# Stick-breaking attention on eight cores: keys and values in natural block order, two suffix passes a block in place of three

## The chip, the cores and the metric

One Trainium2 chip, all 8 of its NeuronCores, one program on each. Two cores share one of the four prompt streams. The metric is the device time in microseconds of the slowest core.

## What is computed

Two layers of a streaming encoder for 4 prompts of 2048 tokens and 32 running streams of 16 new tokens each. Layer 0 projects the normalised input into forgetting-attention heads and stick-breaking heads, runs both mixers, gates and projects; layer 1 is a gated MLP with a spatial mix. The change concerns the stick-breaking heads of layer 0, on the prompts:

```python
def sb_core(q, k, v, qpos, kpos):
    z = jnp.einsum('bqhd,bkhd->bhqk', q, k).astype(jnp.float32) * ATTN_SCALE
    before = kpos[None, :] < qpos[:, None]
    log_stay = jnp.where(before, jax.nn.log_sigmoid(-z), 0.0)
    after = lax.cumsum(log_stay, axis=3, reverse=True) - log_stay
    a = jnp.where(before, jnp.exp(jax.nn.log_sigmoid(z) + after), 0.0)
    return jnp.einsum('bhqk,bkhd->bqhd', a.astype(v.dtype), v)
```

With sp = softplus(z), the weight of a key is exp(z - sp - the sum of sp over all later keys of that query). So each block of 128 keys needs the sum over the later keys of its own block and the sum over all later blocks.

## The kernel before

**Who has what.** The two cores of a stream each take 8 of its 16 blocks of 128 query tokens (`OWN`, line 19) and project keys and values for all 16. A core's keys lie in its buffers as 8 own blocks and then 8 other blocks: `KT` (keys turned, two heads, columns by token), `Vg` (values, by block). Pair `pp` is own block `pp` (z = 0) and other block `pp` (z = 1). Which of the two comes first in the stream differs from core to core and from pair to pair, and all cores run one program; so constants that each core loads (`cst_b`, `cst_h`: masks and factors of 1 or 0) decide it.

**Stages.** Layer 0 goes through 8 groups of two heads (`GROUPS`): four of stick-breaking (g = 0 to 3), four of forgetting attention. `PLAN[g]` is the written order of a group's events, walked by every engine in its own `..._window` function. Each group has 28 steps: per head 12 prompt steps (pairs 7 down to 0 for query columns 512 to 1023, then 3 down to 0 for columns 0 to 511) and two stream steps. While one group's attention runs, the projections of the next group and the gates of this one run between its steps as tiles: `K` (keys of other blocks), `O` (own keys, by token, also an output), `X` (transposes own keys to `KT`), `V`, `Q`, and the gates `G`. The tiles of group 0 run in the start, `PLAN[-1]`, between the normalisation and transposition of the 17 token blocks. A tile's matmuls (lines 769, 776, 751) go to banks 0 to 2 in turn; VectorE copies it out (`dve_tile`, lines 788 to 809), and ScalarE, after VectorE, makes the output copy of own key and value tiles (line 860), from which a store goes out. TensorE takes a bank again three tiles later, once those copies are done.

**A step** s, in TensorE's order: `Z` scores of s (line 1010, and a mask of 128 columns on the diagonal, 1013), `V` values of s - 2 (line 1130), `C` suffix of s - 1 (`pe_suffix_sb`, lines 1091 to 1098), then tiles. ScalarE makes exp(z) of s (line 1031), after `C` the weights of s - 1 (line 1111, which read the bank that the suffix passes added to) and then softplus of s (line 1045). The scores of s + 1 wait for the weights of s - 1. GpSimd keeps the running sum of sp over all pairs done (`pool_sum_sb`): one add of the step's two sp blocks (line 1066; 1063 in the first step of a half) and one with the running sum so far (line 1070). Both are for the next step.

**The suffix step** adds to the score bank of each of the pair's blocks three products with sp: a triangular matrix of -1 times the block's own sp (line 1091), a full matrix of -1 times the running sum of the pairs before (1096), and a full matrix of -1 or 0, by which block comes first, times the other block's sp (1098). Six matmuls a step; in a half's first step four, as there is no running sum. `lo` is the first query column that the pair's own block reaches, `lo1` that of the pair before: on the diagonal the first 128 columns have no running sum.

GpSimd's queue also issues the weight slabs (line 460) and the cached keys and values (lines 900, 908), in the order of `pool_window`: an add at event `Z`, the cached values at a stream step's `V`, a slab behind the last tile that used its buffer.

Of the kernel before, what the change touches and what calls it, by code (L numbers as in the profile page):

```python
# [17 lines left out]
OWN = {0: [0, 3, 4, 7, 8, 11, 12, 15], 1: [1, 2, 5, 6, 9, 10, 13, 14]}  # L18
# [8 lines left out]
(B_ID, B_ONES, B_SEL, B_MLE, B_SAME, B_NLE, B_NLT, B_NEV, B_NOD, B_NBDLE, B_NBDLT) = range(11)  # L27
(H_SLI, H_ONES, H_EV, H_OD) = range(4)
(C_TRILE, C_ONES, C_EV, C_OD, C_SL, C_BDTRI, C_ID) = range(7)
NBC, NHC, NFC = 11, 4, 7  # L30
# [49 lines left out]
NSB = 4  # L80
# [163 lines left out]
SUM1_NO = {}  # L244
# [8 lines left out]
sum_, sum1_, last_ = 0, 0, None  # L253
for g_ in range(NSB):
    for s_, (k_, hh_, b_, pp_) in enumerate(STEPS[1]):
# [3 lines left out]
        if pp_ > 0:  # L259
            sum_ += 1  # L260
            if pp_ < (7 if b_ else 3):
                sum1_ += 1
        SUM_NO[g_, s_] = sum_
        SUM1_NO[g_, s_] = sum1_
# [25 lines left out]
FOX_HALVES = [(g_, hh_, base_) for g_ in range(NSB, 8) for hh_ in range(2) for base_ in (512, 0)]  # L290
KEY_TILE = {(g_, i_): T_ for T_, (k_, g_, a_, i_) in enumerate(TILE) if k_ == "O"}


def build_program():
# [17 lines left out]
    gT_in = din("gT", [128, 48])  # L312
# [23 lines left out]
    with st:  # L336
# [31 lines left out]

        def bank_bf(i):
            return banks[i][:, :].bitcast(BF16)  # L370
# [10 lines left out]
        def not_other_first(pp):  # L381
            return cst_b[:, (B_NOD, B_NEV)[pp % 2], :]

        def minus_own_first(pp):
            return cst_h[:, (H_EV, H_OD)[pp % 2], :]

        def minus_other_first(pp):
            return cst_h[:, (H_OD, H_EV)[pp % 2], :]

        gT = main.take([128, 48], F32)  # L390
# [27 lines left out]
        rowf = rC.take([128, 32], F32)  # L418
        rowg = rC.take([128, 32], F32)
# [7 lines left out]
        Srun = [rC.take([128, 512], F16) for _ in range(2)]  # L427
        rsum = view_at(sums_off, [128, 4], F32)
        mixq = view_at(sums_off + 2048, [128, 4, 128], BF16)
# [248 lines left out]
        def pe_forget(pe, part):  # L678
# [13 lines left out]
            for other in range(2):  # L692
                oo = o[:, 64 * other:64 * other + 64].rearrange("p (a b h) -> p a b h", a=4, b=2)
                lf = logf[:, 8 * (1 - other):8 * (1 - other) + 8, :].rearrange("p (a b) h -> p a b h", b=2)
                for par in range(2):
                    ins = pe.matmul(out=oo[:, :, par, :], lhsT=E_f[par if other else 1 - par], rhs=lf[:, :, par, :],
                                    start=False, stop=(other == 1 and par == 1))
# [1515 lines left out]
```

## Time and profile before

| | us |
|---|---|
| median of 3 runs | 2301.86 (2300.78 to 2302.91) |
| the profiled execution, its own time | 2301.05 |
| its span, on core 6, the slowest | 2299.5 |
| spans of the 8 cores | 2290.2 to 2299.5 |
| TensorE busy | 2208.4 |
| ScalarE, VectorE, GpSimd busy | 779.3, 633.1, 436.9 |
| start, up to the first scores | 0 to 147 |
| stick-breaking groups | 147 to 725 |

The profile is one execution on the slowest core. "Busy" is the union of an engine's instructions; a matmul's listed duration reaches past the start of the next, so the price of one is the distance between starts. The granted clock is given as a share of full speed. A releaser is what ended an idle time.

### The profile page before, as it was taken

How to read it: one execution, taken by the hardware profiler on the slowest of the kernel's cores; microseconds unless marked ns; L12 is line 12 of the kernel's file. 1: busy time of each engine (PE TensorE's matmuls, PEld its weight loads, DVE VectorE, ACT ScalarE, POOL GpSimd, SP SyncE). 2: the span in 40 equal slices, each digit the busy share in tenths (PEclk: the TensorE clock that was granted, in tenths of full speed). 3: DMA queues.
4: the chain of work that ended last, by engine and by line, in shares of the span. 5: the costliest groups of instructions: out<-in, count | busy, mean ns of one | idle time of the engine just before them, and what ended most of it. 6: DMA issues, size and time to landing. Idle time of an engine off the chain costs nothing.

```text
span 2299.5 us, 49423 instructions; the slowest of 8 cores (2290.2 to 2299.5 us)
## 1 busy us (share of the span) xinstructions
PE 2208.4 (96%) x17341; PEld 1549.1 (67%) x17452; DVE 633.1 (28%) x1324; ACT 779.3 (34%) x2189; POOL 436.9 (19%) x603
## 2 busy tenths in 40 slices
PE   5799999999999999999799999999999999999998
PEld 4666767667677777777544788886666666655564
DVE  4641111111112444444534200033312221211114
ACT  4426555555554434343611344441000000001111
POOL 1022323323231111110110011142233233210000
PEclk9899999999999999999899999999999999999999
DMA  9844434434344655547983343436644544446354
GB/s 229 215 76 66 83 68 85 76 64 82 70 85 80 116 91 97 107 82 130 150 210 138 83 79 59 72 57 98 98 77 77 95 75 78 72 75 142 71 117 156
DMA packets 107384, 228.85 MB, mean 100 GB/s; under 512 B 16784, under 2 KB 42000, under 8 KB 101392
## 3 DMA queue, kind: packets, MB, share of 16 engines
q0 software_dynamic: 63936, 142.63, 38.6%
q1 hardware_dynamic: 40176, 80.66, 11.3%
q8 instruction: 155, 2.54, 0.5%
q10 hardware_dynamic: 3040, 2.39, 0.3%
q14 instruction: 77, 0.63, 0.1%
HBM read 331.48 MB, written 36.77 MB: 160 GB/s over the span
## 4 chain that ended last, share of the span: by engine, by line
PE 92%; DMA 3%; issue 2%; ACT 2%; DVE 1%; ACTq 0%; POOL 0%; DVEq 0%; POOLq 0%; SPq 0%
PE bank L1803 21%; PE bank L776 16%; PE bank L769 13%; PE bank L1739 11%; PE bank L2021 11%; PE bank L1525 5%; PE bank L1091 1%; DMA arena<-w_in 1%; PE bank L1281 1%; PE bank L1098 1%; PE bank L1010 1%; PE bank L1130 1%; DMA o_sv<-arena 1%; PE bank L1096 1%; PE bank L1201 1%
## 5 line engine op out<-in xcount | busy, mean ns | idle before, releaser
L776 PE MATMUL bank<-arena 128*128 128x256 bf16 (+2 forms) x3840 | 454.8, 276 | 24.0 <-ACT arena L860 12.1
L1803 PE MATMUL bank<-arena 128*128 128x368 bf16 (+1 forms) x3072 | 477.6, 317 | 0.0
L776 PEld LDWEIGHTS bank<-arena 128*128 128x128 bf16 (+1 forms) x3840 | 377.2, 100 | 86.4 <-issue 29.7
L1803 PEld LDWEIGHTS bank<-arena 128*128 128x128 bf16 x3072 | 297.9, 98 | 169.4 <-issue 0.2
L769 PE MATMUL bank<-arena 128*128 128x368 bf16 (+3 forms) x1764 | 303.1, 325 | 2.8 <-issue 1.9
L1739 PE MATMUL bank<-arena 128*128 128x256 bf16 (+1 forms) x2304 | 255.2, 273 | 1.5 <-DVE arena L1570 1.5
L2021 PE MATMUL bank<-arena 128*128 128x448 bf16 (+5 forms) x1440 | 250.5, 337 | 0.0
L1739 PEld LDWEIGHTS bank<-arena 128*128 128x128 bf16 (+1 forms) x2304 | 226.1, 99 | 30.3 <-issue 7.0
L769 PEld LDWEIGHTS bank<-arena 128*128 128x128 bf16 x1792 | 164.0, 98 | 119.6 <-issue 1.2
L2021 PEld LDWEIGHTS bank<-arena 128*128 128x128 bf16 (+1 forms) x1440 | 142.1, 99 | 108.2 <-issue 3.0
L460 POOL DMA_DIRECT2D arena<-w_in x192 | 104.4, 560 | 568.9 <-PE bank L1739 312.5
L1836 ACT ACTIVATE arena<-bank 128x368 bf16<-128x368 f32 (+1 forms) x96 | 38.5, 473 | 439.9 <-PE bank L1803 439.9
L1249 ACT ACTIVATE arena<-arena 128x512 bf16<-128x512 f32 (+1 forms) x192 | 107.9, 607 | 113.3 <-DVE arena L1224 110.9
L1916 DVE SCALAR_TENSOR_TENSOR arena<-bank,arena 128x512 f32<-128x512 f32 x64 | 45.1, 747 | 365.1 <-PE bank L1786 365.1
L1712 POOL TENSOR_TENSOR arena<-arena 128x1088 bf16<-128x1088 f32 x32 | 71.7, 2242 | 351.8 <-ACT arena L1836 351.8
L1031 ACT ACTIVATE arena<-bank 128x512 f32<-128x512 f32 (+3 forms) x224 | 91.4, 458 | 115.3 <-PE bank L1013 81.1
L1525 PE MATMUL bank<-arena 128*128 128x512 bf16 (+1 forms) x564 | 126.6, 383 | 2.2 <-DVEq L490 1.6
L796 DVE CAST arena<-bank 128x256 bf16<-128x256 f32 (+1 forms) x136 | 57.5, 423 | 197.7 <-PE bank L776 197.7
L1111 ACT ACTIVATE arena<-bank 128x512 bf16<-128x512 f32 (+3 forms) x224 | 91.5, 465 | 45.1 <-PE bank L1098 31.0
L1224 DVE TENSOR_TENSOR arena<-bank,arena 128x512 f32<-128x512 f32 (+1 forms) x192 | 98.2, 552 | 30.7 <-PE bank L1204 17.7
L1066 POOL TENSOR_TENSOR arena<-arena 128x256 f16<-128x256 f16 (+1 forms) x64 | 61.9, 968 | 226.6 <-ACT arena L1045 226.2
L1525 PEld LDWEIGHTS bank<-arena 128*128 128x128 bf16 (+1 forms) x576 | 57.3, 100 | 68.5 <-issue 4.4
(179 smaller groups left out, 2060.2 us busy)
## 6 DMA issues: line engine op xcount, KB each, us to landing
arena<-w_in POOLq DMA_DIRECT2D x320, 256.0 KB, 8.6
arena<-xall SPq DMA_DIRECT2D x24, 1024.0 KB, 9.9
arena<-w_out POOLq DMA_DIRECT2D x12, 896.0 KB, 17.0
arena<-csk POOLq DMA_DIRECT2D x16, 512.0 KB, 5.6
arena<-csv POOLq DMA_DIRECT2D x16, 512.0 KB, 5.4
arena<-cfk POOLq DMA_DIRECT2D x16, 512.0 KB, 6.2
arena<-cfv POOLq DMA_DIRECT2D x16, 512.0 KB, 8.3
arena<-w_out POOLq DMA_DIRECT2D x8, 1024.0 KB, 14.5
```

The costliest lines, as they stand in the source:

```text
L460: pool.dma_start(out=v[:, 4 * q:4 * q + 4, 0:256], in_=src[:, 1024 * q:1024 * q + 1024].rearrange("p (c n) -> p c n", c=4)).then_inc(s_sla ...
L769: ins = pe.matmul(out=bk[:, 0:c1 - c0], lhsT=w[:, c, hh * 128:(hh + 1) * 128], rhs=hT[:, c, c0:c1], start=(c == 0), stop=(c == 15))
L776: ins = pe.matmul(out=bk[0:rows, 0:264 if n == 1 else 256], lhsT=hT[:, c, t0:t0 + rows], rhs=w[:, c, :], start=(c == 0), stop=(c == 15))
L1031: act.activation(out=ubuf[z][0:rows, cs], in_=o[z][0:rows, cs], func=AF.Exp).then_inc(s_e, 1)
L1111: act.activation(out=abuf[n % 2][z][0:rows, cs], in_=o[z][0:rows, cs], func=AF.Exp).then_inc(s_a, 1)
L1224: dve.tensor_tensor(out=ubuf[z][:, lo:512], in0=o[z][:, lo:512], in1=Frow[fox_half(g, hh, base) % 2][:, lo:512], op=ALU.subtract).then_inc ...
L1249: act.activation(out=abuf[s % 2][z][:, lo:512], in_=ubuf[z][:, lo:512], func=AF.Exp, bias=Fneg[:, kb, h0 + hh:h0 + hh + 1], scale=1.0).the ...
L1525: ins = pe.matmul(out=banks[4 + t % 4][0:rows, :], lhsT=mixT[:, hd, i * 128:i * 128 + rows], rhs=wo(hd, q), start=(hd == 0), stop=(hd == 15))
L1712: pool.tensor_tensor(out=gT_view(c), in0=tprod, in1=szb, op=ALU.mult).then_inc(s_gt, 1)
L1739: ins = pe.matmul(out=bk[0:rows, 0:256], lhsT=h1T[:, c, i * 128:i * 128 + rows], rhs=w[:, c, :], start=(c == 0), stop=(c == 15))
L1803: ins = pe.matmul(out=o, lhsT=slab[:, k, wc], rhs=h1T[:, k, t0:t1], start=(k == 0), stop=(k == 15))
L2021: ins = pe.matmul(out=banks[OUT1_BANKS[t % 8]][0:rows, 0:n], lhsT=gT_view(c)[:, i * 128:i * 128 + rows], rhs=out1_slab(j)[:, c, :], start= ...
```

## The change

Own blocks are now every second block of the stream: blocks 0, 2, 4, ... on one core of the two, 1, 3, 5, ... on the other. In the stick-breaking groups the keys and values lie in natural order: slot 2j holds block 2j, slot 2j + 1 block 2j + 1. Whether an own block belongs in the even or the odd slot differs between cores, so VectorE writes each key and value tile to both slots, times a weight of 1 or 0 that each core loads (`by_slots`): the first tile of a pair writes, the second adds to what lies there. Then the odd block of a pair is the later one on every core (z = 0 is now the odd block), so a block needs the triangular pass and one pass more: the odd block with the running sum, the even block with `Sodd`, which is the running sum plus the odd block's sp, made by GpSimd in the same step. The running sum of the next step is `Sodd` plus the even block's sp. On a diagonal pair the first 128 columns have no running sum; there the even block takes the odd block's sp itself. The mask constants change accordingly, the forget sums of the start take two matmuls in place of four, and two small buffers of the forgetting groups move under the stick-breaking ones.

```diff
-OWN = {0: [0, 3, 4, 7, 8, 11, 12, 15], 1: [1, 2, 5, 6, 9, 10, 13, 14]}
+OWN = {h: list(range(h, 16, 2)) for h in (0, 1)}
...
+        def by_slots(eng, other, dst, src, prior):
+
+            for s in range(2):
+                w = slot_weight(other, s)
+                if prior:
+                    ins = eng.scalar_tensor_tensor(out=dst(s), in0=src, scalar=w, in1=dst(s), op0=ALU.mult, op1=ALU.add)
+                else:
+                    ins = eng.tensor_scalar(out=dst(s), in0=src, scalar1=w, scalar2=None, op0=ALU.mult)
+            return ins
...
-            if kind == "K":
+            if kind == "K" and GROUPS[g][0]:
+                x = KEY_TURN[g, i - 2]
+                if x < T:
+                    dve.wait_ge(s_ed, DVE_EV[x])
+                kt = KT[g % 2][:, hh, 1024 * (i - 2):1024 * (i - 1)].rearrange("p (j s n) -> p j s n", s=2, n=128)
+                by_slots(dve, 1, lambda s: kt[:, :, s, :], bk.rearrange("p (j n) -> p j n", j=4), x < T).then_inc(s_ed, 1)
+            elif kind == "K":
...
+                if GROUPS[g][0] and i < 16:
+                    if i >= 8:
+                        dve.wait_ge(s_ed, DVE_EV[VALUE_TILE[g, i - 8]])
+                    by_slots(dve, int(i >= 8), lambda s: Vg[g % 2][:, 2 * (i % 8) + s, :].rearrange("p (h n) -> p h n", h=2)[:, :, 0:128],
+                             bk[:, 0:256].rearrange("p (h n) -> p h n", h=2), i >= 8).then_inc(s_ed, 1)
+                    return
...
+            elif kind == "X" and i < 2 and GROUPS[g][0]:
+                for h in range(2):
...
+                    ins = by_slots(dve, 0, lambda s: kt[:, :, s, :],
+                                   bank_bf(T % 3)[:, 512 * h:512 * (h + 1)].rearrange("p (j n) -> p j n", j=4), k < T)
+                ins.then_inc(s_ed, 1)
...
             for z in range(2):
-                kb = 8 * z + pp
+                kb = 2 * pp + 1 - z
...
-            if kind == "c" or pp == 0:
+            if kind == "c":
                 return
...
-            if k == 0:
-                pool.tensor_tensor(out=new[:, lo:512], in0=spb[n % 2][0][:, lo:512], in1=spb[n % 2][1][:, lo:512], op=ALU.add
-                                   ).then_inc(s_S, 1)
+            if k:
+                pool.wait_ge(s_sp, 2 * n + 1)
+                pool.wait_ge(s_S, SUM_NO[divmod(PRIOR[g, s], NSTEP)])
+                pool.tensor_tensor(out=Sodd[:, lo1:512], in0=hi[:, lo1:512], in1=Srun[k % 2][:, lo1:512], op=ALU.add
+                                   ).then_inc(s_So, 1)
+            if pp == 0:
                 return
-            pool.tensor_tensor(out=new[:, lo:512], in0=spb[n % 2][0][:, lo:512], in1=spb[n % 2][1][:, lo:512], op=ALU.add
-                               ).then_inc(s_S1, 1)
-            lo1 = step_lo(base, pp + 1)
-            pool.wait_ge(s_S1, SUM1_NO[g, s])
-            pool.tensor_tensor(out=new[:, lo1:512], in0=new[:, lo1:512], in1=Srun[k % 2][:, lo1:512], op=ALU.add
-                               ).then_inc(s_S, 1)
+            pool.wait_ge(s_sp, 2 * n + 2)
+            if lo < lo1:
+                ins = pool.tensor_tensor(out=new[:, lo:lo1], in0=hi[:, lo:lo1], in1=low[:, lo:lo1], op=ALU.add)
+            if k:
+                pool.wait_ge(s_So, ODD_NO[g, s])
+                ins = pool.tensor_tensor(out=new[:, lo1:512], in0=low[:, lo1:512], in1=Sodd[:, lo1:512], op=ALU.add)
+            ins.then_inc(s_S, 1)
...
             for z in range(2):
-                pe.matmul(out=o[z][:, lo:512], lhsT=minus_SLI, rhs=sp_[z][:, lo:512], start=False, stop=False, skip_group_check=True)
+                ins = pe.matmul(out=o[z][:, lo:512], lhsT=minus_SLI, rhs=sp_[z][:, lo:512], start=False,
+                                stop=(z == 0 and pp == first), skip_group_check=True)
...
+            if lo < lo1:
+                ins = pe.matmul(out=o[1][:, lo:lo1], lhsT=minus_ones, rhs=sp_[0][:, lo:lo1], start=False, stop=(pp == first),
+                                skip_group_check=True)
...
             if pp < first:
-                lo1 = step_lo(base, pp + 1)
                 pe.wait_ge(s_S, SUM_NO[divmod(PRIOR[g, s], NSTEP)])
-                for z in range(2):
-                    pe.matmul(out=o[z][:, lo1:512], lhsT=minus_ones, rhs=Srun[(first - pp) % 2][:, lo1:512], start=False, stop=False, skip_group_check=True)
-            for z in range(2):
-                pe.matmul(out=o[z][:, lo:512], lhsT=minus_other_first(pp) if z else minus_own_first(pp), rhs=sp_[1 - z][:, lo:512],
-                          start=False, stop=True, skip_group_check=True).then_inc(s_c, 1)
+                pe.matmul(out=o[0][:, lo1:512], lhsT=minus_ones, rhs=Srun[(first - pp) % 2][:, lo1:512], start=False, stop=True,
+                          skip_group_check=True).then_inc(s_c, 1)
+                pe.wait_ge(s_So, ODD_NO[g, s])
+                pe.matmul(out=o[1][:, lo1:512], lhsT=minus_ones, rhs=Sodd[:, lo1:512], start=False, stop=True,
+                          skip_group_check=True).then_inc(s_c, 1)
```

**How the instructions move.** TensorE, the suffix step of a full-width pair in group 0 between the values of an earlier step and the next tile; before:

```order
L1130 MATMUL bank<-arena 128x512 [waits sb_weights_made] x2
L1091 MATMUL bank<-arena 128x512 [waits sb_softplus_made]
L1091 MATMUL bank<-arena 128x512
L1096 MATMUL bank<-arena 128x512 [waits sb_running_sum_made]
L1096 MATMUL bank<-arena 128x512
L1098 MATMUL bank<-arena 128x512 x2
L751 MATMUL bank<-arena 128x128 [waits tile_kept_dve,tile_kept_act]
```

and now (line numbers are those of the changed kernel):

```order
L1169 MATMUL bank<-arena 128x512 [waits sb_weights_made] x2
L1123 MATMUL bank<-arena 128x512 [waits sb_softplus_made]
L1123 MATMUL bank<-arena 128x512
L1134 MATMUL bank<-arena 128x512 [waits sb_running_sum_made]
L1137 MATMUL bank<-arena 128x512 [waits sb_sum_with_odd_block_made]
L758 MATMUL bank<-arena 128x128 [waits tile_kept_dve,tile_kept_act]
```

Six passes of 512 columns have become four, and the last of them waits for a sum that is made in this step.

GpSimd, the adds of the last full-width pairs of a half, with the cached keys and values (`csk`, `csv`) in its queue; before:

```order
L1070 TENSOR_TENSOR arena<-arena 128x512 [waits sb_running_sum_begun]
L1066 TENSOR_TENSOR arena<-arena 128x512 [waits sb_softplus_made,sb_suffix_summed,sb_running_sum_made]
L1070 TENSOR_TENSOR arena<-arena 128x512 [waits sb_running_sum_begun]
L900 DMA arena<-csk 128x2048 [waits sb_scores_made]
L1066 TENSOR_TENSOR arena<-arena 128x512 [waits sb_softplus_made,sb_suffix_summed,sb_running_sum_made]
L1070 TENSOR_TENSOR arena<-arena 128x512 [waits sb_running_sum_begun]
L908 DMA arena<-csv 128x2048 [waits proj_tile_made]
```

and now:

```order
L1101 TENSOR_TENSOR arena<-arena 128x512 [waits sb_softplus_made,sb_sum_with_odd_block_made]
L1092 TENSOR_TENSOR arena<-arena 128x512 [waits sb_suffix_summed,sb_softplus_made,sb_running_sum_made]
L1101 TENSOR_TENSOR arena<-arena 128x512 [waits sb_softplus_made,sb_sum_with_odd_block_made]
L928 DMA arena<-csk 128x2048 [waits sb_scores_made]
L1092 TENSOR_TENSOR arena<-arena 128x512 [waits sb_suffix_summed,sb_softplus_made,sb_running_sum_made]
L1101 TENSOR_TENSOR arena<-arena 128x512 [waits sb_softplus_made,sb_sum_with_odd_block_made]
L1092 TENSOR_TENSOR arena<-arena 128x512 [waits sb_suffix_summed,sb_softplus_made,sb_running_sum_made]
L936 DMA arena<-csv 128x2048 [waits proj_tile_made]
```

The first add of a step waits for the first softplus result and the running sum, the second for the first; the half's last pair has got an add, which stands ahead of the load of cached values.

VectorE in the start, one block of tokens: the normalisation, the transposed blocks (128x8x128), and the copies of an X, a V and an O tile; before:

```order
L615 TENSOR_SCALAR arena<-arena 128x2048 [waits norm0_act_steps,xn_transposed]
L628 TENSOR_TENSOR arena<-bank,arena 128x8x128 [waits xn_transposed] x2
L802 COPY arena<-bank 128x2x512 [waits proj_tile_made]
L794 TENSOR_TENSOR arena<-bank,arena 128x8 [waits proj_tile_made]
L796 CAST arena<-bank 128x2x128
L800 CAST arena<-bank 128x256 [waits proj_tile_made]
```

and now:

```order
L625 TENSOR_SCALAR arena<-arena 128x2048 [waits norm0_act_steps,xn_transposed]
L638 TENSOR_TENSOR arena<-bank,arena 128x8x128 [waits xn_transposed] x2
L383 TENSOR_SCALAR arena<-bank,arena 128x4x128 [waits proj_tile_made]
L383 TENSOR_SCALAR arena<-bank,arena 128x4x128 x3
L807 TENSOR_TENSOR arena<-bank,arena 128x8 [waits proj_tile_made]
L383 TENSOR_SCALAR arena<-bank,arena 128x2x128 x2
L819 CAST arena<-bank 128x256 [waits proj_tile_made]
```

The X tile's one copy of both heads has become four writes, the V tile's one copy two.

## Rows read from the trace of the kernel before

**Rows 1.** The page, part 4: the chain that ended last, by engine.
```profile
PE 92%; DMA 3%; issue 2%; ACT 2%; DVE 1%; ACTq 0%; POOL 0%; DVEq 0%; POOLq 0%; SPq 0%
```

**Rows 2.** First and last group: us, busy PE, PEld, DVE, ACT, POOL, clock.
```profile
147.40:291.40 144.00, 140.04 (x1116) 97.63 (x1130) 24.40 (x54) 79.74 (x204) 40.56 (x55) 1.00 0.38 71
...
579.50:724.60 145.10, 141.19 (x1151) 99.15 (x1164) 25.12 (x54) 79.72 (x204) 43.50 (x61) 1.00 0.42 77
```

**Rows 3.** Waits of 147 to 725 us: waiter, releaser, us in total, times, longest.
```profile
ACT arena L860 <- DVE arena L796: 35.1, 36, 1.4
...
PE bank L1010 <- ACT arena L1111: 9.4, 13, 1.4
```

**Rows 4.** Timeline, TensorE, the suffix passes of step 3: start, duration, operation.
```profile
309.33 0.59 PE L1091 MATMUL bank<-arena 128*128 128x512 f16 x2
309.76 0.49 PE L1096 MATMUL bank<-arena 128*128 128x384 f16 x2
310.08 0.59 PE L1098 MATMUL bank<-arena 128*128 128x512 f16 x2
```

**Rows 5.** Timeline, around the scores of steps 4 and 6.
```profile
308.29 0.59 PE L1010 MATMUL bank<-arena 128*128 128x512 bf16 x2 [0.30 <-ACT arena L1111]
...
319.31 1.09 ACT L1111 ACTIVATE arena<-bank 128x512 bf16<-128x512 f32 x2
...
320.81 0.55 PE L975 MATMUL bank<-arena 128*128 128x16 bf16 x16
```

**Rows 6.** Timeline, ScalarE and GpSimd in step 3; then all adds of line 1070.
```profile
308.01 1.17 ACT L1045 ACTIVATE arena<-arena 128x512 f16<-128x512 f32 x2
...
309.45 1.16 POOL L1066 TENSOR_TENSOR arena<-arena 128x512 f16<-128x512 f16 x1 [4.88 <-ACT arena L1045]
...
310.75 0.91 POOL L1070 TENSOR_TENSOR arena<-arena 128x384 f16<-128x384 f16 x1
...
L1070 POOL TENSOR_TENSOR arena<-arena x64: 423/788/1156, 156.9 to 708.8; 128x512 f16<-128x512 f16 x24, 128x128 f16<-128x128 f16 x16, 128x256 f16<-128x256 f16 x16, 128x384 f16<-128x384 f16 x8
```

**Rows 7.** Timeline, softplus and suffix step of a full-width block.
```profile
378.22 1.18 ACT L1045 ACTIVATE arena<-arena 128x512 f16<-128x512 f32 x2
...
381.28 0.59 PE L1091 MATMUL bank<-arena 128*128 128x512 f16 x2
```

**Rows 8.** Timeline, DMA issues in GpSimd's queue and what waits for them.
```profile
333.27 0.57 POOL L908 DMA_DIRECT2D arena<-csv  x1
...
366.38 0.17 PE L956 MATMUL bank<-arena 64*128 64x16 bf16 x1
...
413.70 2.16 POOL L460 DMA_DIRECT2D arena<-w_in  x4 [0.36 <-issue]
...
417.12 0.38 PE L1091 MATMUL bank<-arena 128*128 128x256 f16 x2
```

**Rows 9.** Busy time of each engine in two stretches of the start.
```profile
50.00:60.00 10.00, 10.00 (x113) 9.09 (x111) 9.85 (x15) 5.79 (x11) 2.12 (x4) 1.00 0.81 174
...
110.00:115.00 5.00, 5.00 (x49) 3.93 (x47) 5.00 (x9) 1.21 (x4) 0.00 (x0) 1.00 0.43 81
```

**Rows 10.** Timeline, VectorE in the start: two copies and their successors.
```profile
57.24 0.42 DVE L800 CAST arena<-bank 128x256 bf16<-128x256 f32 x1
57.59 1.28 DVE L615 TENSOR_SCALAR arena<-arena 128x2048 bf16<-128x2048 f32 x1
...
129.33 0.69 DVE L788 CAST arena<-bank 128x512 bf16<-128x512 f32 x1 [2.92 <-PE bank L769]
129.94 2.35 DVE L628 TENSOR_TENSOR arena<-bank,arena 128x1024 bf16<-128x1024 bf16 x2
```

**Rows 11.** Timeline, idle time of VectorE in the start, and the first scores.
```profile
67.91 1.28 DVE L615 TENSOR_SCALAR arena<-arena 64x2048 bf16<-64x2048 f32 x1 [5.80 <-ACT arena L593]
...
115.61 0.54 DVE L809 TENSOR_SCALAR arena<-bank 128x368 bf16<-128x368 f32 x1 [0.50 <-PE bank L769]
...
147.45 0.22 PE L1010 MATMUL bank<-arena 128*128 128x128 bf16 x1 [0.74 <-DVE arena L660]
```

More of the change, by code:

```diff
@@ L24 @@
 SLAB_BYTES = 8192
-(B_ID, B_ONES, B_SEL, B_MLE, B_SAME, B_NLE, B_NLT, B_NEV, B_NOD, B_NBDLE, B_NBDLT) = range(11)
-(H_SLI, H_ONES, H_EV, H_OD) = range(4)
+(B_ID, B_ONES, B_SEL, B_MLE, B_SAME, B_NLE, B_NSE, B_NSO, B_NOD, B_NBDLE, B_NBDLT) = range(11)
+(H_SLI, H_ONES) = range(2)
 (C_TRILE, C_ONES, C_EV, C_OD, C_SL, C_BDTRI, C_ID) = range(7)
-NBC, NHC, NFC = 11, 4, 7
+NBC, NHC, NFC = 11, 2, 7
 NCST = NBC + NHC + NFC
@@ L243 @@
 SUM_NO = {}
-SUM1_NO = {}
+ODD_NO = {}
 PRIOR = {}
@@ L290 @@
 FOX_HALVES = [(g_, hh_, base_) for g_ in range(NSB, 8) for hh_ in range(2) for base_ in (512, 0)]
+VALUE_TILE = {(g_, i_): T_ for T_, (k_, g_, a_, i_) in enumerate(TILE) if k_ == "V"}
+KEY_TURN = {(g_, i_): T_ for T_, (k_, g_, a_, i_) in enumerate(TILE) if k_ == "X"}
+OTHER_KEYS = {(g_, a_, i_ - 2): T_ for T_, (k_, g_, a_, i_) in enumerate(TILE) if k_ == "K"}
 KEY_TILE = {(g_, i_): T_ for T_, (k_, g_, a_, i_) in enumerate(TILE) if k_ == "O"}
@@ L367, in take, with slot_weight @@
                 return view_at(off, shape, dt)
+        def slot_weight(other, s, rows=128):
+            return gT[0:rows, 48 + (s ^ other):49 + (s ^ other)]
+        def by_slots(eng, other, dst, src, prior):
[6 more added lines that the diff above has]
+            return ins
         def bank_bf(i):
@@ L379, in build_program @@
         minus_ones = cst_h[:, H_ONES, :]
[L381 to L390, printed above, removed]
+        not_other_first = cst_b[:, B_NOD, :]
+        gT = main.take([128, 50], F32)
         lngbT = main.take([128, 64], F32)
@@ L427, in build_program @@
         Srun = [rC.take([128, 512], F16) for _ in range(2)]
+        Sodd = rC.take([128, 512], F16)
         rsum = view_at(sums_off, [128, 4], F32)
+        rowf = view_at(sums_off + 256, [128, 32], F32)
+        rowg = view_at(sums_off + 512, [128, 32], F32)
         mixq = view_at(sums_off + 2048, [128, 4, 128], BF16)
@@ L692, in pe_forget @@
             for other in range(2):
[L693 to L697, printed above, removed]
+                ins = pe.matmul(out=o[:, 64 * other:64 * other + 64], lhsT=E_f[1 - other],
+                                rhs=logf[:, 8 * (1 - other):8 * (1 - other) + 8, :], start=False, stop=(other == 1))
             ins.then_inc(s_F, 1)
@@ L1012, in pe_scores_sb @@
                 if diag:
-                    ins = pe.matmul(out=o[z][:, lo:lo + 128], lhsT=ident_b, rhs=not_other_first(pp) if z else cst_b[:, B_NLT, :],
+                    ins = pe.matmul(out=o[z][:, lo:lo + 128], lhsT=ident_b, rhs=cst_b[:, (B_NSO, B_NSE)[z], :],
                                     start=False, stop=True)
@@ L1203, in pe_scores_fox @@
                 if diag:
-                    ins = pe.matmul(out=o[z][:, lo:lo + 128], lhsT=ident_b, rhs=not_other_first(pp) if z else cst_b[:, B_NLE, :],
+                    ins = pe.matmul(out=o[z][:, lo:lo + 128], lhsT=ident_b, rhs=not_other_first if z else cst_b[:, B_NLE, :],
                                     start=False, stop=True)
@@ L2128, in build_program, with _own_slots @@
     return nc
+def _own_slots(half):
+    return (1.0, 0.0) if half == 0 else (0.0, 1.0)
 def _consts(half):
@@ L2133, in _consts @@
     k, q = i[:, None], i[None, :]
-    ev, od = (1.0, 0.0) if half == 0 else (0.0, 1.0)
+    ev, od = _own_slots(half)
     full = np.ones((128, 128))
@@ L2183 @@
         m["cst"] = _consts(half)
+        m["gT"] = np.ascontiguousarray(np.concatenate([gT, np.tile(np.array(_own_slots(half), np.float32), (128, 1))], axis=1))
         in_maps.append(m)
```

39 lines of the change are left out of this document (24 added, 15 removed).

## The prediction

> **What bounds the kernel now.** I read the page first, for the whole span: TensorE makes up 92% of the chain that ended last [rows 1]. The table by stage comes next, because such shares average over stages with different limits. The stick-breaking stage runs from 147.4 to 724.6 us as four groups of 144 to 145 us each. In every one TensorE is busy for 140 or 141 us at full granted clock (1.00), ScalarE for 80, GpSimd for 41 to 44 and VectorE for 25; the first and the last of the four stand in [rows 2]. The reader is to see that only TensorE has no room there: a column taken off it shortens the stage by its streaming time, except where TensorE was waiting already. The list of waits says how much that is: 9.4 us in 13 waits for ScalarE's weights, the largest entry of TensorE with a named releaser [rows 3]. The stage before it, 0 to 147 us, has other limits, and comes further down.
>
> **The passes that go.** The instruction order counts them. Before, the suffix step of the 96 prompt blocks issues 544 matmuls (192 triangular, 160 with the running sum, 192 with the other block of the pair) of 204,800 columns. Now it is 416 (192 triangular, 64 of 128 columns, 80 with the running sum, 80 with the sum that holds the odd block) of 139,264 columns. The net by width: 96 fewer of 512, 32 fewer of 384, 32 fewer of 256, 32 more of 128. The timeline of a step gives the price from one pair's start to the next pair's: 0.43 us for two of 512, 0.32 for two of 384 [rows 4]; by the same rate 256 columns take 0.11 each and 128 take 0.055. So 96 x 0.215 + 32 x 0.16 + 32 x 0.11 - 32 x 0.055 = 20.6 + 5.1 + 3.5 - 1.8 = **27.5 us**, all of it TensorE's own time in a stage that TensorE bounds.
>
> **Where the saving is lost to ScalarE.** At 308.29 us TensorE stands 0.30 us for the weights of step 2 [rows 5]. In ScalarE's order the three functions of a gate tile and the exponentials of step 3's scores stand ahead of them, and that chain starts when the gate tile's matmuls end, ahead of the suffix step. So what the suffix step of step 2 saves (640 columns, 0.27 us) is waited out: 4 groups x 0.27 = 1.1 us. At step 6 the weights of step 4 end at 320.40 and TensorE comes at 320.81 [rows 5]; it now comes 0.43 earlier, and with a little for the semaphore waits about 0.1: 0.4 in four groups. Together **1.5 us** lost.
>
> **The new wait.** The last pass now needs the sum that GpSimd makes inside the same step, where before it needed only the sum of the step before. GpSimd's add needs just the first of the step's two softplus results, though. Worked out for the tightest step: the softplus pair takes 1.17 us from 308.01, its first half (0.63) ends at 308.64; GpSimd starts 0.27 after ScalarE ends (309.18 to 309.45), so at 308.91; 384 columns take 0.91: 309.82 [rows 6]. TensorE starts this suffix step at 309.33 and reaches the new pass after two of 512, one of 128 and one of 384: 0.43 + 0.055 + 0.16, at 309.98. From GpSimd to TensorE I have no row; between 0 and the 0.27 from ScalarE to GpSimd the pass waits 0 to 0.1 us: 0 to 0.4 us over four groups. In most steps the suffix step starts 1 to 3 us after the softplus (381.28 against 379.40) [rows 7], so the handoff has that much more room. I take **0**. Were the cover gone, each of the 80 steps with such a handoff would wait out what is left of a 1.15 us add.
>
> GpSimd's queue: the add of a step stands behind four weight-slab issues once a group (413.70 to 415.86); the next suffix step starts at 417.12 and needs only an add of 128 columns, 0.42 us [rows 6, 8]. The last block of a half had no add and gets one, ahead of the load of cached values issued at 333.27; it goes out some 3.7 us later, and its values are wanted at 366.38 [rows 8]. Both cost 0.
>
> **The copies that are doubled.** VectorE writes every key and value tile of the four groups to both slots: 64 + 16 + 8 copies become 128 + 32 + 32. In the groups loaded during the stick-breaking stage that is about 10 us more in each 144 for an engine that is busy 25 of them [rows 2]: hidden. Only ScalarE notices, since its copy of an own value tile waits for VectorE's (36 such waits) [rows 3]; it comes some 0.35 us later, and so do the exponentials and softplus behind it, which have 1.9 us of room at such a step [rows 7]: 0, or up to 24 x 0.35 = 8.4 us without that cover.
>
> In the start VectorE has less room: it is busy 9.85 of 10 us at 50 to 60 and 5.00 of 5 at 110 to 115 [rows 9]. The added writes there are priced from one operation's start to the next: 0.35 for a copy of 256 and 0.61 for a key tile of 512 [rows 10], and a turned key tile, four writes in place of one copy, I put at one more of 0.61: 16 x 0.35 + 4 x 0.61 + 2 x 0.61 = 9.3 us. That is the upper bound; the lower is 0. No row shows an accumulating write from a bank; the plain copies stand for it. Up to 62 us, where VectorE is full, the lateness grows to about 5 x 0.35 + 0.61 = 2.4 us; behind that VectorE stands idle 5.80 us for ScalarE, and from 115 us on it has gaps of half a microsecond a token block [rows 11] for a write of 0.35. I take **1.5 us**, over half of the 2.4. The two fp32 matmuls saved in the forget sums end behind VectorE's last key tiles: 0.
>
> Here a rule is weighed. In the trace the operation behind a copy of 256 starts 0.35 us after it, although the copy lasts 0.42 [rows 10]. The Trainium skill (VectorE: DVE Perf Modes, The DRAIN you can't avoid) says that the next operation starts only when the pipeline has emptied. By that the 16 value writes would cost 0.42 each, and the upper bound in the start would be 10.4 us; the trace does not agree, by 0.07 us.
>
> **The sum.** The profiled execution took 2301.05 us (span 2299.5), 0.8 below the median of the runs shown: 2301.05 - 27.5 + 1.5 + 1.5 = **2276.5 us**.
>
> **Rivals.** (A) *The start passes its lateness on.* VectorE is full in two stretches [rows 9], so the doubled writes may reach the first scores (147.45 [rows 11]) undiminished: 9.3 in place of 1.5 gives 2284.3, and with half of ScalarE's 8.4, 2288. Against it: the gaps named above. 17%.
> (B) *The handoff inside the step is late everywhere, and the kernel is slower.* Place: TensorE's last pass, in 80 steps. It outweighs the gain, with 4.6 us on top, from (24.5 + 4.6) / 80 = 0.36 us of waiting a step on average: 2306. With typically 2 us of room that wants adds of over 3 us, where the longest took 1.156 us [rows 6]. Slower 3%, no change 2%.
> (C) *VectorE's accumulating writes block GpSimd's adds.* They read a bank, the old half from SBUF and the weight column from SBUF. If an add had to wait out one such write (0.42 to 0.69 us, as the copies last [rows 10]), the three tightest steps of a group would wait some 0.6, 0.4 and 0.3: 5 us in four groups, 2281.7. No add was stretched past 1.156 us by what ran beside it, but no operation of that form was among it. 8%. This is a rule of the Trainium skill (SBUF — State Buffer, Who interferes with whom): a VectorE instruction with two SBUF inputs and a GpSimd instruction that reads SBUF exclude each other.
> That the change does not do what it says is ruled out by the counts of the instruction order.
>
> **How the numbers follow.** Forecast 70%, with its own range 2271 (nothing lost, and the spread of the runs) to 2281. C lies just above, A to 2288. The range 2270 to 2287 leaves out half of A, B and a little below. This kernel's measurement can tell 0.2%, 4.6 us, from no change: faster 0.95 (forecast, A, C), same 0.02, slower 0.03.
>
> **What would show it.** Each group of the stick-breaking stage 6.3 to 6.9 us shorter (near 137.5); TensorE's suffix lines at 139,264 columns; waits on GpSimd at the last pass near 0; a first score within 2 us of 147.45; the 0.30 us wait near step 4 grown to about 0.57. It is wrong if waits on GpSimd's sum add up to more than 3 us, if the first score comes after 150, or if the groups keep 144 us.

## The result, and the profile after

The changed kernel takes 2278.42 us (median; 2276.72 in the fastest run), against 2301.91 for the kernel before on the same chip: a ratio of the means of 0.9911, 95% interval 0.9886 to 0.9936. The medians alone give 0.9898, as two of the 13 executions, 2300.76 and 2304.27, raise the mean. It is faster, and the prediction of 2276.5 was 1.9 us low. The profiled execution took 2277.97 us, against 2301.05 before. Medians here and below leave out executions in which the four cores of a die ran slower at a lower granted clock, and in two_gates_late and cache_loads_late, whose profiles had cores 4 to 7 in that state, stage lengths are those of cores 0 to 3 alone.

The table by stage, the four stick-breaking groups of the changed kernel on core 7, its slowest core (columns as in [rows 2]):

```profile
148.40:289.20 140.80, 135.84 (x1117) 95.17 (x1118) 37.73 (x81) 78.88 (x204) 45.91 (x70) 1.00 0.39 73
289.20:427.10 137.90, 134.90 (x1114) 94.86 (x1114) 37.49 (x79) 79.07 (x204) 48.13 (x75) 1.00 0.45 79
427.10:565.20 138.10, 134.86 (x1114) 94.93 (x1115) 37.53 (x79) 78.73 (x204) 48.26 (x75) 1.00 0.43 79
565.20:703.20 138.00, 134.95 (x1115) 94.99 (x1116) 24.59 (x53) 78.81 (x204) 48.29 (x75) 1.00 0.45 80
```

Three groups are 138 us in place of 144 to 145 [rows 2], the first is 140.8. VectorE is 13 us busier in three of them, GpSimd about 5. From a core's first score to its first score of the forgetting groups ("the stage" from here on) the mean over the cores fell from 577.4 to 554.8 us: 22.5 less. The first score comes at 143.3 on average in both kernels, at 148.38 on the slowest core (147.45 before). So nearly the whole difference lies in the stage (what comes behind it took 0.8 us less, 1573.8 against 1574.6), and 5 us of the 27.5 that the passes are worth did not arrive.

The list of waits, same core and stretch: waiter, releaser, us in total, times, longest:

```profile
PE bank L1038 <- ACT arena L1150: 11.9, 13, 1.5
PE bank L1038 <- DVE arena L670: 0.9, 1, 0.9
PE bank L783 <- issue: 0.2, 1, 0.2
PE bank L984 <- issue: 0.2, 1, 0.2
PE bank L1137 <- POOL arena L1092: 0.2, 1, 0.2
```

Waits for weights are 2.5 us longer than in [rows 3]; for GpSimd's new sum there is one visible wait. Timeline of the second group around the scores of steps 4 and 6, TensorE, GpSimd, ScalarE:

```profile
304.77 0.59 PE L1038 MATMUL bank<-arena 128*128 128x512 bf16 x2 [0.56 <-ACT arena L1150]
305.81 0.59 PE L1123 MATMUL bank<-arena 128*128 128x512 f16 x2
306.24 0.22 PE L1128 MATMUL bank<-arena 128*128 128x128 f16 x1
306.29 0.33 PE L1134 MATMUL bank<-arena 128*128 128x384 f16 x1
306.45 0.33 PE L1137 MATMUL bank<-arena 128*128 128x384 f16 x1
306.74 6.11 PE L776 MATMUL bank<-arena 128*128 128x512 bf16 x32
...
314.86 1.91 PE L783 MATMUL bank<-arena 128*128 128x256 bf16 x16
316.88 0.54 PE L1003 MATMUL bank<-arena 128*128 128x16 bf16 x16
...
305.35 0.91 POOL L1092 TENSOR_TENSOR arena<-arena 128x384 f16<-128x384 f16 x1 [4.65 <-ACT arena L1073]
...
314.17 0.51 ACT L876 ACTIVATE arena<-arena 128x368 f32<-128x368 f32 x1
314.58 1.07 ACT L1059 ACTIVATE arena<-bank 128x512 f32<-128x512 f32 x2
315.54 1.09 ACT L1150 ACTIVATE arena<-bank 128x512 bf16<-128x512 f32 x2
316.50 1.17 ACT L1073 ACTIVATE arena<-arena 128x512 f16<-128x512 f32 x2
```

The reader is to see three things. The wait of 0.30 us in [rows 5] has become 0.56. GpSimd's odd sum ends at 306.26, and TensorE starts the pass on it at 306.45: 0.19 apart, the tightest step of this group (in step 1 of the first group the two are 0.15 apart, and the one visible wait stands there). And ScalarE comes from a gate tile's functions through exponentials to the weights of step 4 without a pause; they end at 316.63, and the scores of step 6 start at 316.88, some 0.28 behind the end of the tile ahead of them (16 matmuls of 0.109 from 314.86: 316.60), which the profile lists as no wait.

### The profile page after: what moved, and what is told of

The parts are those of the page before. It is cut to its first block, busy times and chain, and to the rows that moved or that the text cites. A ratio compares the mean times of both kernels' runs of the same rounds, so it can differ in the third digit from the quotient of the medians.

```text
span 2276.4 us, 49657 instructions; the slowest of 8 cores (2266.6 to 2276.4 us)
## 1 busy us (share of the span) xinstructions
PE 2189.1 (96%) x17320; PEld 1533.0 (67%) x17320; DVE 681.8 (30%) x1428; ACT 775.6 (34%) x2189; POOL 458.1 (20%) x659
## 4 chain that ended last, share of the span: by engine, by line
PE 92%; DMA 3%; ACT 2%; issue 2%; DVE 1%; ACTq 0%; POOL 0%; DVEq 0%; POOLq 0%; SPq 0%
PE bank L1845 21%; PE bank L783 17%; PE bank L776 13%; PE bank L1781 11%; PE bank L2063 11%; PE bank L1567 6%; DMA arena<-w_in 1%; PE bank L1038 1%; PE bank L1169 1%; PE bank L1123 1%; PE bank L1320 1%; DMA o_sv<-arena 1%; PE bank L1240 1%; PE bank L987 1%; PE bank L1826 1%
## 5 line engine op out<-in xcount | busy, mean ns | idle before, releaser
L1092 POOL TENSOR_TENSOR arena<-arena 128x512 f16<-128x512 f16 (+3 forms) x80 | 68.9, 861 | 280.2 <-ACT arena L1073 276.1
L1864 ACT ACTIVATE arena<-bank 128x256 bf16<-128x256 f32 x144 | 55.2, 383 | 133.5 <-PE bank L1781 133.5
```

## The experiments

The account that they test: distances between the starts of successive suffix steps, before against after on core 6, show for each of the 96 steps what was saved, to be set against what its columns are worth. 5.3 us are missing there (4.3 to 6.2 on the other cores): 2.1 in steps 0 and 1 of the first group, where the other cores miss 0.9 to 1.8; and in every group 0.27 at step 2, 0.12 at step 3, 0.27 at step 4, and 0.14 to 0.27 at steps 9 and 10 together.

Each ratio below is one of means, against the kernel before, measured beside that run on the same chip. The runs lie on several chips, where the medians of the kernel before are 2301.9 to 2304.9 us.

**passes_back, passes_back_full: are the passes the gain?** The first puts the removed columns back through zeros of 64 columns (`zeros_h`), the second with the 128-column matrix in use:

```diff
+            pe.matmul(out=o[0][0:64, lo:512], lhsT=zeros_h, rhs=sp_[0][:, lo:512], ...)
+            if pp < first:
+                pe.matmul(out=o[0][0:64, lo1:512], lhsT=zeros_h, rhs=sp_[0][:, lo1:512], ...)
```

```diff
+            pe.matmul(out=o[0][:, lo:512], lhsT=minus_ones, rhs=sp_[1][:, lo:512], ...)
+            if pp < first:
+                pe.matmul(out=o[1][:, lo1:512], lhsT=minus_ones, rhs=sp_[0][:, lo1:512], ...)
```

> The changed kernel with the 65,536 columns that the change took off put back as passes through a matrix of zeros, so that they add nothing: one of the block's width and one of the running sum's width ahead of each suffix step (204,800 columns again, in 592 matmuls). Theory (the gain is TensorE's passes and nothing else): the stick-breaking stage returns from 555 to 576 to 579 us, groups 1 to 3 to 144.0 to 144.5 each, the time to 2299 to 2303 us. Rival (part of the gain comes from the new order of blocks, or from suffix sums that end sooner): it stays under 2295.

> The changed kernel with the 65,536 columns put back as passes with the full 128 x 128 matrix that is loaded there anyway: each block's two softplus halves are summed once more (the weights come out too small). The earlier run with passes of 64 weight columns came out 42 us longer in the stick-breaking stage than the changed kernel, where 22.5 were expected. Theory (the passes are the gain, and the rest of that run was the change between weights of 64 and of 128 columns): the stage takes 576 to 579 us on average over the cores, groups 1 to 3 144.0 to 144.5, 2299 to 2304 us. Rival (added passes cost more than their streaming time whatever their shape, so the order of sums matters): over 585 us for the stage.

The first came out at 2324.68 us (ratio 1.009, 1.0075 to 1.0105), its stage at 597.2: theory and rival both missed. TensorE's timeline shows why (its line 1124 is the added pass):

```profile
304.62 0.22 PE L1043 MATMUL bank<-arena 128*128 128x128 bf16 x1
304.77 0.24 PE L1124 MATMUL bank<-arena 128*64 128x128 f16 x1
304.94 0.28 PE L1128 MATMUL bank<-arena 128*128 128x128 f16 x2
305.07 0.22 PE L1133 MATMUL bank<-arena 128*128 128x128 f16 x1
```

From the matmul before it to the narrow one it is 0.15 us, and 0.17 from there to the next, where 128 columns take 0.055: 0.1 us is lost at each change of width. The second run has no such change. It took 2306.76 us (2303.18 for the kernel before beside it), ratio 0.9998 (0.9974 to 1.0022), its stage 578.5 in the median of the cores, against 577.4 before and 597.1 with the narrow passes; the second and third group took 144.05 us, as before (144.03). Time and mean stage (579.3) lie a little above what was expected: in the first group two cores waited 1.9 and 3.6 us for the weights (1.1 to 1.2 on three others) and lost 1.7 and 3.4 us to the clock behind it. In the same order of blocks and sums, with the columns back, the time is back: the columns are the gain.

**third_pass_out: what is it worth in the old order?**

```diff
-            for z in range(2):
-                pe.matmul(out=o[z][:, lo:512], lhsT=minus_other_first(pp) if z else minus_own_first(pp), ...)
```

> The kernel before with its third passes left out, so the later block of a pair is not summed and the weights are wrong there: 131,072 columns, 8,192 fewer than in the changed kernel (0.9 us a group), with single copies in the old order and no sum handed over inside a step. Theory (nothing but passes counts, and the same 1 to 2 us a group is given back to ScalarE): groups 1 to 3 at 136.8 to 137.5, stage 550 to 553 us, 2273 to 2277 us. Rival (the doubled writes or the handoff cost the changed kernel several us): below 2271, with a shorter first wait and groups under 136.5.

2278.55 us, ratio 0.9905 (0.987 to 0.994); stage 549.6, groups of 137.0. That is 5.2 us under the changed kernel's stage, 3.5 of them for its 8,192 columns less, 1.7 for something that only the changed kernel has. The total is no shorter than the changed kernel's and missed the forecast by 1.6 us. The profiled execution (2276.86) shows where the stage's gain went: first scores on average 1.3 us later (on the slowest core 150.7), and 1.2 us more behind the stage; why is not shown. At steps 2 and 4 this kernel loses 0.32 and 0.27 as well: that part is not the change's own. At step 3 it loses nothing.

**no_handoff and odd_sum_late: the sum inside the step.** One does without it (with the waits on GpSimd's reads moved elsewhere), one makes it later:

```diff
-                pe.wait_ge(s_So, ODD_NO[g, s])
-                pe.matmul(out=o[1][:, lo1:512], lhsT=minus_ones, rhs=Sodd[:, lo1:512], ...)
+                pe.matmul(out=o[1][:, lo1:512], lhsT=minus_ones, rhs=Srun[(first - pp) % 2][:, lo1:512], ...)
```

```diff
+                for r in range(1):
+                    pool.tensor_tensor(out=Sodd[:, lo1:512], in0=hi[:, lo1:512], in1=Srun[k % 2][:, lo1:512], op=ALU.add
+                                       ).then_inc(s_So, 1)
+                    pool.wait_ge(s_So, ODD_NO[g, s] - 1 + r)
                 pool.tensor_tensor(out=Sodd[:, lo1:512], ...)
```

> The changed kernel with its last pass on the running sum of the step before, in place of the sum with the odd block that GpSimd makes inside the step (the adds are still made, nothing waits for them in the suffix step; the odd block is not summed). Theory (the handoff costs only the 0.12 us that the tightest step of a group, its fourth, saves too little): the stage 0.3 to 0.7 us shorter than 554.7, the fourth step's saving full at 0.37. Rival (the handoff costs in many steps): over 2 us shorter.

> The changed kernel with GpSimd's odd sum made twice, each time waited for, so the sum that TensorE's last pass waits for comes one add (0.43 to 1.15 us) later in each of the 80 steps. From the margins between the end of GpSimd's add and the start of that pass in one group of the changed kernel (0.19, 0.32, 0.44 us at the three tightest steps, over 1.0 at the other 17): 0.7 + 0.7 + 0.1 + 0.1 us and some 0.1 to 0.2 for the semaphores at each, so 1.6 to 2.4 us a group of waits on GpSimd, 6 to 9 us in all, 2284 to 2288 us. Rival (the handoff is never on the path, ScalarE's weights absorb it): under 2 us. Other rival (many steps were near their limit already): over 12 us.

Without the handoff the stage is 553.0, 1.8 shorter, more than the theory's 0.7. The time of the one execution, 2282.05, is no measure of it: what comes behind the stage took 2.7 us longer there than in the changed kernel. By steps on core 6: 0.12 at step 3 and some 0.09 at step 10 of every group, and 0.41 at step 1 of the first, where the softplus is late: 1.3 us in all, and nearly the same on the other cores; the rest lies in the first group's first step, which varies from core to core (0.6 shorter to 0.35 longer). At step 3 the tile behind the last pass starts 0.29 us after it in the changed kernel (306.45 to 306.74) and 0.16 without the handoff.

With the late sum the stage of core 1 grew by 13.3 us, not by 6 to 9; the two runs took 2298.99 and 2299.91. Five steps lose there and not three: 1.05 us at step 3, 1.22 at step 5, some 0.5 at step 10, and in three groups 0.6 at steps 17 and 18, whose margins of over 1.0 had not shown it. The timeline at step 3:

```profile
310.44 0.91 POOL L1096 TENSOR_TENSOR arena<-arena 128x384 f16<-128x384 f16 x1
...
310.33 0.33 PE L1138 MATMUL bank<-arena 128*128 128x384 f16 x1
311.50 0.32 PE L1141 MATMUL bank<-arena 128*128 128x384 f16 x1 [0.84 <-POOL arena L1096]
```

GpSimd ends at 311.35, TensorE starts 0.15 later: that is the handoff for which the kernel before had no row. With it and 0.14 between the two adds, the margins give 1.0 for this step; 1.05 was lost. On other cores the stage grew by up to 20 us, and there the clock fell too. The table by stretch shows the longest fall, on core 4 (columns as in [rows 2]), and below it the matmul behind the wait that came ahead of the fall:

```profile
152.00:156.00 4.00, 4.00 (x40) 3.46 (x38) 0.42 (x1) 0.00 (x0) 0.00 (x0) 1.00 0.70 141
156.00:160.00 4.00, 1.33 (x8) 0.87 (x8) 0.85 (x2) 3.71 (x12) 0.43 (x1) 0.78 0.00 0
160.00:164.00 4.00, 3.82 (x19) 2.46 (x18) 0.00 (x0) 2.02 (x6) 3.04 (x7) 0.50 0.23 72
164.00:168.00 4.00, 4.00 (x27) 2.58 (x25) 0.42 (x1) 0.85 (x2) 0.49 (x1) 0.87 0.10 33
...
158.77 0.48 PE L1038 MATMUL bank<-arena 128*128 128x384 bf16 x1 [2.67 <-ACT arena L1154]
```

TensorE was busy for 1.33 of 4 us, the granted clock went to 0.50 (1.2 of 2.4 GHz) and came back: (0.22 + 0.50 + 0.13) x 4 = 3.4 us of its time. This wait is not the late sum's: that core's first late sum starts at 159.48. ScalarE was late with the weights, as the first gate stood behind the store of the forget sums, which took 5.9 us here, 4.4 on core 1 (see cache_loads_late). Two more falls on that core took 1.7 us each. They came behind the 1.48 us wait for the weights of step 9, as did six more on six other cores, where the changed kernel has one such fall on eight cores; core 1 had none.

**single_copies: the doubled writes.**

```diff
-            for s in range(2):
-                w = slot_weight(other, s)
...
+            return eng.tensor_copy(out=dst(other), in_=src)
```

> The changed kernel with one plain copy of every key and value tile in place of the two weighted writes, which leaves the blocks in the right slot only on every second core and the rest in the wrong one. Theory (the doubled writes lie beside other work): 2276 to 2279 us, groups 1 to 3 within 0.3 us of 138.0, VectorE some 45 us less busy, the start shorter by 0 to 2 us. Rival (the start passes the lateness on, or ScalarE's copies wait for it): 4 to 9 us below the changed kernel, 2269 to 2274.

2279.62 us, ratio 0.9892 (0.9876 to 0.9909); stage 555.1 (two cores with a fall of the clock, 1.7 each), the first score at 144.6 on average, VectorE 50 us less busy. The doubled writes cost nothing that shows, in the start or in the groups.

**gates_late, before_gates_late: all gate functions out of the way.** In ScalarE's window of a stick-breaking group:

```diff
-                if what == "tile":
+                if sb and what == "tile" and TILE[x][0] in "GH":
+                    gate = x
+                elif what == "tile":
                     act_tile(act, x)
...
                         act_softplus_sb(act, g, x + 1)
+                    if gate is not None:
+                        act_tile(act, gate)
+                        gate = None
```

> The changed kernel with ScalarE's three functions of a gate tile moved behind the next weights and softplus in its order (24 gate tiles in the stick-breaking stage). Theory (what the change saved too little, 5.3 us in the stage, and most of the 11.9 us of waits for weights come from the gate functions that stand ahead of the weights, in the first group with the store of the forget sums ahead of them): waits of TensorE for weights under 5 us, the stage at 545 to 550 us, 2268 to 2275 us. Rival (ScalarE is late anyway, or a tile then waits for its bank until the gate is made): waits under other names, the stage at 553 to 557.

> The kernel before with the same move of the gate functions. Theory: its 9.4 us of waits for weights go too, the stage comes to 568 to 573 us from 577.4, and against the run of the changed kernel with the same move the difference is the full price of the passes, 26 to 28 us, in place of 22.5. Rival (the saving is lost elsewhere): the difference stays at 22 to 24 us.

Both stages missed their theory, and both kernels became slower: 2309.24 us (ratio 1.0022, 1.0010 to 1.0034), stage 581.6; and 2332.97 (1.0121, 1.0098 to 1.0144), stage 606.5. The waits of TensorE in gates_late, core 2:

```profile
PE bank L1169 <- DVE arena L1189: 11.7, 4, 2.9
PE bank L776 <- DVE arena L819: 11.7, 4, 2.9
PE bank L783 <- DVE arena L819: 2.6, 5, 1.7
PE bank L1038 <- ACT arena L1150: 2.3, 4, 0.6
```

The waits for weights did go, from 11.9 to 2.3 us. But VectorE's product of a gate stands ahead of its copies and of a half's output product, and now waited for the late gate; TensorE stood 2.9 us behind each, twice a group, and behind these waits the clock fell to 0.50, for 15 to 19 us of lost time a core (summed as above). The steps tell where: steps 2 to 4 gained 1.0, 0.12 and 0.27 us in every group, and all the loss lay behind them, around the third to fifth gate. The two stages are 24.9 us apart. With the clock's part taken out it would be some 26, but so large a correction proves little.

**two_gates_late, before_two_gates_late, three_gates_late.** The condition above becomes

```diff
+                if sb and what == "tile" and TILE[x][0] == "G" and TILE[x][2:] in ((0, 2), (1, 2)):
```

and in the third run `(1, 1)` joins, whose product VectorE no longer makes ahead of a half's output product:

```diff
-                if gate is not None and (is_gate or (what == "V" and ends_or_stream(g, x))):
+                if gate is not None and (is_gate or (what == "V" and ends_or_stream(g, x)
+                                                     and not (sb and TILE[gate][2:] == (1, 1)))):
                     dve_gate(dve, gate)
```

> The changed kernel with only the first two gate tiles of a group moved behind the next weights and softplus in ScalarE's order; the other four stay. In the run with all six moved, the steps around these two (the first five of a group) came 1.4 us shorter a group, and the losses (VectorE's waits for the third to fifth gate, and the clock at 0.50 behind them) all lay in later steps. Theory (what the change saves too little in steps 2 to 4 and in the first group's first step is these gates' work ahead of the weights): the stage at 548 to 551 us against 554.7, no clock under 1.00, 2271 to 2276 us. Rival (VectorE's late gate product holds its copies here too): 554 or more.

> The kernel before with its first two gate tiles of a group moved in the same way. Theory (the same gates took 5.3 us of the change's saving): it gains less than the changed kernel does, the stage at 574.5 to 576.5 us, and against the changed kernel with the same move the difference is 25.5 to 27.5 us, near the full price of the passes. Rival (the saving is lost to something else): the difference stays at 22 to 24.

> As the run with two gates moved, and the fifth gate tile (ahead of the 1.48 us wait near step 11, four times) moved as well, with its product on VectorE behind the half's output product, whose wait for it made TensorE stand 2.93 us a group in the run with all six moved. Theory: another 4 to 6 us off the stage, 543 to 547 us, 2266 to 2271 us. Rival (VectorE's copy of the turned keys or the bank then waits for the gate): a wait of TensorE on VectorE of over 1 us a group, the stage not under 549, or slower where the clock falls behind it.

| kernel | stage, us | time | before beside it | ratio |
|---|---|---|---|---|
| before | 577.4 | 2301.91 | | |
| before_two_gates_late | 573.7 | 2299.78 | 2304.9 | 0.9981 (0.9970 to 0.9992) |
| changed | 554.8 | 2278.42 | 2301.9 | 0.9911 (0.9886 to 0.9936) |
| two_gates_late | 548.6 | 2274.54, 2274.74 | 2304.9 | 0.9870 (0.9849 to 0.9891) |
| three_gates_late | 542.8 | 2266.70, 2269.95 | 2304.9 | two runs, no interval |

With the two gates moved, the change is worth 25.1 us of stage in place of 22.5, a little under the 25.5 expected: steps 2 and 3 now give their full price, step 4 still loses 0.27 (it came back only where the third gate was moved, in gates_late), and the first group's step 1 loses 0.2 to 0.9 on the four cores. So the first two gates' place was half of what was missing (2.6 of 5.0). The fifth gate brought another 5.8 us; what is left of the waits in three_gates_late, core 0:

```profile
PE bank L1038 <- ACT arena L1150: 2.3, 4, 0.6
PE bank L783 <- DVE arena L819: 1.0, 1, 1.0
```

That kernel is faster than both, by some 36 us against the kernel before beside it.

**cache_loads_late: the first group's 2 us.**

```diff
-                elif what == "L" and x == 1:
-                    pool.wait_ge(s_pt, SLAB_END[0] + 1)
-                    load_cache_v(pool, 0)
-                    load_cache_k(pool, 1)
...
                         pool_sum_sb(pool, g, x)
+                    if g == 0 and x == 0:
+                        pool.wait_ge(s_Fs, 16)
+                        load_cache_v(pool, 0)
+                        load_cache_k(pool, 1)
```

> The changed kernel with the two loads of cached keys and values (1 MB) ahead of the first group issued only when the store of the forget sums has landed. Theory (in the first group the first gate waits for that store, and the store waits behind the loads): it lands in 2 to 3 us in place of 4.2 to 5.1, TensorE's wait of 1.0 to 1.8 us in the first group falls under 0.6, the stage comes to 553 to 554 us. Rival (the store takes its time by itself): it still lands after 4 us, and the stage keeps 554.7.

First the changed kernel's ScalarE and the issues of that stretch (KB each, us from issue to landing):

```profile
154.39 0.46 ACT L872 ACTIVATE arena<-bank 128x352 f32<-128x352 f32 x1 [4.76 <-DMA f_scr<-arena]
```

```profile
arena<-csk POOLq DMA_DIRECT2D x1, 512.0 KB, 7.8
o_sk<-arena SPq DMA_DIRECT2D x2, 128.0 KB, 3.2
f_scr<-arena SPq DMA_DIRECT2D x1, 32.0 KB, 4.7
```

The store of the forget sums took 3.6 to 4.0 us in the kernel before on the eight cores, and 4.2 to 5.1 here. With the loads behind it, it took 2.1 and 2.0 us on cores 0 and 3, the first group's early wait (1.3 and 1.2 us in the changed kernel) was gone and their stage 552.3 and 552.4; on cores 1 and 2 it still took 3.9 and 3.6, with a wait of 0.67 and 0.36. So the theory holds on two cores of four; what held the store on the other two is open, and so is why it is slower after the change.

## Why the prediction came out, step by step

- **The passes, 27.5 us: right.** Putting the columns back on the matrix in use restored the time; all steps but those named above saved their price within 0.04 us, with few exceptions (of up to 0.15).
- **Lost to ScalarE, 1.5 us: too small.** The 0.27 at step 2 came as forecast. For the wait at step 6 it said "about 0.1"; 0.27 was lost at step 4, whose weights that wait is for: the scores came 0.25 us after the weights ended, and the prediction had allowed next to nothing for the way from ScalarE to TensorE. The 0.05 that step 9 saves was waited out too, at the longest of the 13 waits: the prediction had counted it in the 9.4 us and not worked it out. On core 6, before and after:

```profile
346.54 0.32 PE L1010 MATMUL bank<-arena 128*128 128x384 bf16 x1 [1.43 <-ACT arena L1111]
...
336.79 0.32 PE L1038 MATMUL bank<-arena 128*128 128x384 bf16 x1 [1.48 <-ACT arena L1150]
```

What else steps 9 and 10 lose is gone in no_handoff, but for 0.09 in the first group. Nor was the first group's first gate in the sum, which waits for a store: 0.9 to 2.1 us with the handoff's 0.4. In all some 4 us on core 6, beside the 1.3 of the next point.
- **The new wait, 0 (0 to 0.4): too small.** 1.3 us by no_handoff. The list of waits shows 0.2 of it; the rest stands as gaps of a tenth of a microsecond behind the pass. The arithmetic had found the tightest step of a later group and put its wait at 0 to 0.1 (0.12 measured; the first softplus takes 0.65 there, not 0.63); steps 1 and 10 were not in it.
- **The doubled writes in the start, 1.5 us (0 to 9.3): too large.** Nothing was measurable. VectorE did stay full there (9.77 of 10 us at 50 to 60, 4.85 to 5.00 of 5 from 110 to 125), yet TensorE's first score did not move on average. Rival A fell with it. An accumulating write of 256 lasted 0.48 us and its successor started 0.39 to 0.40 after it. The Trainium skill (VectorE: DVE Perf Modes, The DRAIN you can't avoid) has the next operation wait until the pipeline is empty, but says in the same place that one which is not held back starts earlier; the trace shows the earlier start, and the prediction weighed only the first half of the rule.
- **Rival C fell on its price.** On core 7, 15 of the 56 adds of 512 columns ran beside an accumulating write; they took 1.14 to 1.16 us, as the others did. Two of them, with the writes:

```profile
394.09 0.88 DVE L381 SCALAR_TENSOR_TENSOR arena<-bank,arena 128x256 bf16<-128x256 f32 x2 [2.68 <-PE bank L783]
```

```profile
393.23 1.14 POOL L1092 TENSOR_TENSOR arena<-arena 128x512 f16<-128x512 f16 x1 [6.72 <-ACT arena L1073]
394.51 1.15 POOL L1101 TENSOR_TENSOR arena<-arena 128x512 f16<-128x512 f16 x1
```

So that rule of the Trainium skill (SBUF — State Buffer, Who interferes with whom) shows no effect here; these writes take one of their two tensors from a bank.
- **Rival B** was refuted for this kernel, but its place is real: with one add more in the chain the stage grew by 13 to 20 us, where the change had saved 22.5.
- Against "what would show it": groups shortened by 6.06 and the first by some 4, where 6.3 to 6.9 was said; the 0.30 us wait grew to 0.56 (0.57 said); the first score came within 1 us. That the total came so near is in part luck, as the errors nearly cancelled: 3.5 us more lost in the stage, 1.5 less in the start, and 0.8 less behind the stage, for which the prediction had no term.

## What to carry to other kernels

What is taken off the engine that bounds a stage comes back only where no second chain is as long; set against the price of the columns step by step, the savings show where one is, and the order of that second engine is the next thing to change (here another 12 us of stage). Moving work behind what is urgent moves its consumers too: look at every queue that waits for it in order, or the wait returns elsewhere, larger. Before a handoff is made longer, measure its margins at every step and not only at the tightest: a sum that came one add later cost 13 us of stage where the three tightest steps promised 6 to 9.

## What the runs showed of the hardware

- Matmuls with 64 weight columns between ones with 128 lose about 0.1 us at each change: 597.1 - 578.5 = 18.6 us of stage for 96 such places.
- In gates_late the clock stood at 0.50 for a while behind most of TensorE's 64 waits of 2.9 us, 1.7 or 3.4 us of lost time a fall; the stages of the cores differ by these steps. Behind the 1.48 us wait for weights of step 9 it fell only at times: in eight of 32 places with the late sum, in one of 32 in the changed kernel (core 3, 0.62 at 192 to 196 us, stage 556.2).
- GpSimd to TensorE takes 0.15 us (odd_sum_late, step 3: 311.35 to 311.50).
